# Routing an expert layer: raw rows turned and multiplied inside the output product, affinity parts on GpSimd, first fetches with the picked indices themselves

### What does this kernel compute?

```python
    h = h + jnp.einsum('bld,de->ble', merged, w_out[layer])       # L = 528 rows: 16 meta tokens, 512 of x
    h = h + expert_choice_ffn(rms_norm_2(h, g_ffn[layer]), w_router[layer], w_gate[layer],
                              w_up[layer], w_down[layer])
    return rms_norm_2(h, g_final)[:, N_META:]

def expert_choice_ffn(u, w_router, w_gate, w_up, w_down):
    cap = CAPACITY_FACTOR * L // N_EXPERTS                         # 66 tokens for each of 16 experts
    logits = jnp.einsum('bld,de->ble', u, w_router).astype(jnp.float32)
    aff = jax.nn.softmax(logits, axis=-1)
    top_aff, top_idx = lax.top_k(jnp.swapaxes(aff, 1, 2), cap)
    xs = jax.vmap(lambda ub, ib: ub[ib])(u, top_idx)
    hid = jax.nn.silu(jnp.einsum('becd,edf->becf', xs, w_gate)) * jnp.einsum('becd,edf->becf', xs, w_up)
    y = jnp.einsum('becf,efd->becd', hid, w_down) * top_aff[..., None].astype(u.dtype)
    return jax.vmap(lambda yb, ib: jnp.zeros((L, d), yb.dtype).at[ib.reshape(-1)].add(yb.reshape(-1, d)))(y, top_idx)
```

### Which lines change?

- TensorE turns the rows of `h` unscaled inside the output product, each half of the columns once it is updated, and multiplies them by the router's weights. The gains are multiplied into these weights beforehand, and the root of a row's mean square into its logits afterwards, when VectorE takes them out of the bank.
- The last four k tiles of the product's second half run with the row tiles outermost. Its upper parts have four buffers in place of two. ScalarE and VectorE take the turned halves out of their banks; ScalarE squares, and GpSimd makes the root, tile by tile.
- The three bfloat16 parts of the affinities are made by GpSimd, after the token rows; TensorE waits for them before the picks. Constants are set before the product, and the slots are counted from one, which leaves out two VectorE steps.
- Two experts' numbers are copied out first, not four, and the first four fetches read the picked numbers where they lie. The two first remainders of expert 0's weights are made with the others, after the first fetched rows.
- The router's weights are loaded without a wait for the last update of `h`. Buffers have new addresses (left out below).

```diff
-EARLY_SPLITS = 2
-EARLY = 4
+EARLY = 2
...
-            sp.wait_ge(h_upd, H_FFN)
             for dst, src in ((router_w[:, :, :], A["w_router_2"][0].rearrange("(k p) n -> p k n", p=P)),
...
-        def logits_pe(pe, t):
-            r = rows_of(t)
-            if t == 0:
-                pe.wait_ge(moe_in, MOE_CONST)
-            for k in range(KT):
-                last = pe.matmul(bank[5][0:r, t * EXPERTS:(t + 1) * EXPERTS], xT[:, k, t * P:t * P + r], router_w[:, k, :],
-                                 start=(k == 0), stop=(k == KT - 1))
-            if t == QT:
-                last.then_inc(rt_l, 1)
...
             last.then_inc(rt_st, 1)
+            pe.wait_ge(rt_p, 1)
             for e in range(EXPERTS):
                 pe.wait_ge(rt_oh, e + 1)
...
-        def route_dve(dve):
+        def route_ready_dve(dve):
             dve.wait_ge(moe_in, MOE_CONST)
+            dve.tensor_tensor(router_w[:, :, :], router_w[:, :, :], gains[:, GAIN[7], :].unsqueeze(2).broadcast_to([P, KT, EXPERTS]),
+                              ALU.mult).then_inc(gains_in, 1)
             dve_t.inc(dve.memset(logits[:, :, :], 0.0))
             dve_t.inc(dve.memset(slot_T[:, :, :], -1.0))
             dve_t.inc(dve.memset(ones_row[:, :], 1.0))
             for i in range(2):
                 step(dve, dve.tensor_copy(token_aff[:, :, :, i], token_no[:, i, :].unsqueeze(2).broadcast_to([P, T2, EXPERTS])))
+
+        def route_dve(dve):
             dve.wait_ge(rt_l, 1)
-            dve_t.inc(dve.tensor_copy(logits[:, 0:QT, :], bank[5][:, 0:QT * EXPERTS].rearrange("p (t n) -> p t n", n=EXPERTS)))
-            step(dve, dve.tensor_copy(logits[0:META, QT, :], bank[5][0:META, QT * EXPERTS:T2 * EXPERTS]))
+            dve.wait_ge(norm_sd, stat(7) + T2)
+            dve_t.inc(dve.tensor_tensor(logits[:, 0:QT, :], bank[4][:, 0:QT * EXPERTS].rearrange("p (t n) -> p t n", n=EXPERTS),
+                                        rstd[:, 0:QT].unsqueeze(2).broadcast_to([P, QT, EXPERTS]), ALU.mult))
+            step(dve, dve.tensor_scalar(logits[0:META, QT, :], bank[4][0:META, QT * EXPERTS:T2 * EXPERTS], rstd[0:META, QT:T2], None, ALU.mult))
...
-            dve.wait_ge(rt_a, 1)
-            rest = logits[:, :, :]
-            for i in range(2, PICKS):
-                step(dve, dve.tensor_copy(token_aff[:, :, :, i], rest))
-                if i < PICKS - 1:
-                    step(dve, dve.tensor_tensor(aff_rest[:, :, :], rest, token_aff[:, :, :, i], ALU.subtract))
-                    rest = aff_rest[:, :, :]
...
-            dve_t.inc(dve.tensor_scalar(n_above[:, 1:2], n_above[:, 0:1], -1.0, float(CAP), ALU.mult, ALU.add))
-            step(dve, dve.tensor_tensor_scan(count[:, :], ones_row[:, :], equal[:, :], 0.0, ALU.mult, ALU.add))
-            step(dve, dve.scalar_tensor_tensor(equal[:, :], count[:, :], n_above[:, 1:2], equal[:, :], ALU.is_le, ALU.mult))
+            step(dve, dve.tensor_tensor_scan(count[:, :], ones_row[:, :], equal[:, :], n_above[:, 0:1], ALU.mult, ALU.add))
+            step(dve, dve.scalar_tensor_tensor(equal[:, :], count[:, :], float(CAP), equal[:, :], ALU.is_le, ALU.mult))
             step(dve, dve.tensor_tensor(above[:, :], above[:, :], equal[:, :], ALU.add))
 
             step(dve, dve.tensor_tensor_scan(count[:, :], ones_row[:, :], above[:, :], 0.0, ALU.mult, ALU.add))
-            step(dve, dve.tensor_tensor(work[:, :], count[:, :], above[:, :], ALU.mult))
-            dve.tensor_scalar(work[:, :], work[:, :], -1.0, None, ALU.add).then_inc(rt_s, 1)
+            dve.tensor_tensor(work[:, :], count[:, :], above[:, :], ALU.mult).then_inc(rt_s, 1)
...
-                if e == EARLY + 1:
+                if e == EARLY:
...
+        def parts_pool(pool):
+
+            pool.wait_ge(rt_a, 1)
+            rest = logits[:, :, :]
+            for i in range(2, PICKS):
+                pool_t.inc(pool.tensor_copy(token_aff[:, :, :, i], rest))
+                pool.wait_ge(norm_ms, pool_t.value())
+                if i < PICKS - 1:
+                    pool_t.inc(pool.tensor_tensor(aff_rest[:, :, :], rest, token_aff[:, :, :, i], ALU.subtract))
+                    pool.wait_ge(norm_ms, pool_t.value())
+                    rest = aff_rest[:, :, :]
+            pool.sem_inc(rt_p, 1)
...
+        def ex_get_first(pool, e):
+            pool.wait_ge(ex_xt, e + 1)
+            pool.indirect_dma_start(xs[:, e % 2, :], None, u_dram[:, :],
+                                    bass.IndirectOffsetOnAxis(ap=pick_no[:, e:e + 1], axis=0)).then_inc(ex_x[e % 2], 16)
...
+        def w_out_upper(j):
+            return (w2_hi, w_out_hi)[j % SPLITS // SPLITS2][:, j % SPLITS2, :]
+
+        def w_out_pool(pool):
+            for j in range(KT):
+                if j < SPLITS:
+                    pool.wait_ge(br_mm, 2 * BR_SPLITS - SPLITS2 + min(j, 1) + 3)
+                else:
+                    pool.wait_ge(out_used, OUT_NAMES.index("w_out") * (KT - 1) + j - SPLITS + 1)
+                split2_pool(pool, "w_out", j, 0, SPLIT_BASE["w_out"] + j, w_out_upper(j))
...
+        def w_out_one(pe, n, k, t, w):
+            i, j = n * T2 + t, n * (KT // 2) + k // 2
+            if k == 0 and n == 0 and t in (0, QT):
+                pe.wait_ge(br_m, 2 * KT + 1 + t // QT)
+            if k == 0 and i >= 8:
+                pe.wait_ge(h_upd, H_X2 + i - 7)
+            first, last = output_mm(pe, bank[i % 8][0:rows_of(t), :], (merged_hi, merged_lo), w, k, t)
+            if k % 2 == 0 and j and t == (QT if n and k == KT - 2 else 0):
+                first.then_inc(out_used, 1)
+            if k == KT - 1:
+                last.then_inc(acc_done, 1)
+                if t == QT:
+                    pe.wait_ge(acc_done, H_ALL + (n + 1) * T2)
+                    pe.sem_inc(slot_free, 1)
+            elif k % 2 and t == QT:
+                last.then_inc(slot_free, 1)
...
+        def raw_bank(t, c):
+            return bank[2 + (c * T2 + t) % 2]
+
+        def raw_turn(pe, t, c):
+
+            r, n = rows_of(t), c * T2 + t
+            pe.wait_ge(h_upd, H_X2 + (n + 1 if n >= 2 else n + 3))
+            if n >= 2:
+                if n - 2 < T2:
+                    pe.wait_ge(x3_raw, 2 * QT + n - 1)
+                else:
+                    pe.wait_ge(norm_ev, 2 * norm_base(7) + n - 1 - T2)
+            for k in range(4):
+                last = pe.transpose(raw_bank(t, c)[:, k * P:k * P + r], h[0:r, t, (4 * c + k) * P:(4 * c + k + 1) * P], ident[0:r, 0:r])
+            last.then_inc(norm_tp, 1)
+
+        def raw_taken(t, c):
+            return x_part(xT, t, c), raw_bank(t, c)[:, :].rearrange("p (k n) -> p k n", k=4)[:, :, 0:rows_of(t)]
+
+        def logits_half(pe, t, c):
+            r = rows_of(t)
+            if c == 0:
+                pe.wait_ge(x3_raw, 2 * QT + t + 1)
+                if t == 0:
+                    pe.wait_ge(gains_in, 2)
+                    pe.wait_ge(h_upd, H_X2 + T2)
+            else:
+                pe.wait_ge(norm_ev, 2 * norm_base(7) + t + 1)
+            for k in range(4 * c, 4 * c + 4):
+                last = pe.matmul(bank[4][0:r, t * EXPERTS:(t + 1) * EXPERTS], xT[:, k, t * P:t * P + r], router_w[:, k, :],
+                                 start=(t == 0 and k == 0), stop=(k == KT - 1), skip_group_check=True)
+            if c and t == QT:
+                last.then_inc(rt_l, 1)
...
         def w_out_pe(pe):
 
-            def again(n, t):
-                if n == 0 and t in (0, QT):
-                    pe.wait_ge(br_m, 2 * KT + 1 + t // QT)
-                i = n * T2 + t
-                if i >= 8:
-                    pe.wait_ge(h_upd, H_X2 + i - 7)
-            output_pe(pe, "w_out", merged_hi, merged_lo, w2_hi, T2, lambda n, t: (n * T2 + t) % 8, H_ALL, again)
+            for k in range(KT):
+                w = w_out_weights(pe, 0, k)
+                for t in range(T2):
+                    w_out_one(pe, 0, k, t, w)
+            for k in range(KT // 2):
+                w = w_out_weights(pe, 1, k)
+                for t in range(T2):
+                    w_out_one(pe, 1, k, t, w)
+                for t in ((), (0, 1), (2, 3), (4,))[k]:
+                    raw_turn(pe, t, 0)
+            logits_half(pe, 0, 0)
+            logits_half(pe, 1, 0)
+            w = [w_out_weights(pe, 1, k) for k in range(KT // 2, KT)]
+            for t in range(T2):
+                for k in range(KT // 2, KT):
+                    w_out_one(pe, 1, k, t, w[k - KT // 2])
+                if t:
+                    raw_turn(pe, t - 1, 1)
+                if t < 3:
+                    logits_half(pe, t + 2, 0)
+                if t >= 2:
+                    logits_half(pe, t - 2, 1)
+            logits_half(pe, QT - 1, 1)
+            raw_turn(pe, QT, 1)
+            logits_half(pe, QT, 1)
+
+        def w_out_act(act):
+            act.preload_act_table_set(LN_EXP)
+
+            def square(t, c):
+                r, cols = rows_of(t), slice(c * D // 2, (c + 1) * D // 2)
+                act.wait_ge(h_upd, H_X2 + c * T2 + t + 1)
```

(123 more changed lines are left out.)

### What did one profiled run look like?

How to read it: one execution, slowest core, us unless ns; L and a number is a source line. 1 busy time by engine, 2 the same in 40 slices (tenths; PEclk the granted TensorE clock), 3 DMA queues, 4 the chain that set the end, 5 groups by cost and what they waited for, 6 DMA issues and landing times.

```text
span 2667.2 us, 36761 instructions
## 1 busy us (share of the span) xinstructions
PE 2433.9 (91%) x13767; PEld 1905.5 (71%) x13767; DVE 1331.1 (50%) x2003; ACT 906.1 (34%) x1691; POOL 1052.3 (39%) x992
## 2 busy tenths in 40 slices
PE   7999899999998988899997899979989899499995
PEld 5777688888576656788886788869978897345442
DVE  3344255334465774534444466650277541767674
ACT  3344322222221674322224234340255302145452
POOL 7554444443024006444444444426832374311211
PEclk8999999999999999999998999989999999599998
DMA  4111333333242001333322111113201122299997
GB/s 130 56 56 48 95 95 95 94 95 93 70 112 64 1 1 32 103 95 98 99 80 67 41 45 43 48 32 87 80 25 33 40 87 67 101 312 355 352 353 246
DMA packets 267867, 268.49 MB, mean 101 GB/s; under 512 B 13339, under 2 KB 198518, under 8 KB 267750
## 3 DMA queue, kind: packets, MB, share of 16 engines
q1 hardware_dynamic: 262998, 253.91, 30.0%
q0 software_dynamic: 4752, 12.98, 1.9%
HBM read 256.10 MB, written 10.75 MB: 100 GB/s over the span
## 4 chain that ended last, share of the span: by engine, by line
PE 77%; DVE 7%; ACT 6%; DMA 4%; issue 3%; POOL 2%; SPq 1%; POOLq 0%; DVEq 0%; ACTq 0%
PE psum L2629 16%; PE psum L2633 15%; PE psum L2632 15%; PE psum L2321 3%; PE psum L1542 3%; PE psum L2393 2%; PE psum L2459 2%; DMA ring_tile<-in_w_up 2%; PE psum L2279 2%; PE psum L882 2%; PE psum L2285 1%; PE psum L884 1%; PE psum L2284 1%; PE psum L883 1%; ACT probs_a L1382 1%
## 5 line engine op out<-in xcount | busy, mean ns | idle before, releaser
L2629 PE MATMUL psum<-x_hi,w_hi 128*128 128x264 f32 (+1 forms) x1536 | 525.9, 342 | 39.3 <-DVE x_lo L803 14.9
L2632 PE MATMUL psum<-x_lo,w_hi 128*128 128x264 f32 (+1 forms) x1536 | 515.6, 336 | 0.0
L2704 POOL TENSOR_TENSOR w_lo<-ring_tile,w_hi 128x1024 fp32r<-128x1024 f32 x128 | 307.4, 2402 | 382.8 <-ACT w_hi L2687 380.7
L841 POOL TENSOR_TENSOR w_hi<-ring_tile,one 128x256 fp32r<-128x256 f32 (+1 forms) x288 | 239.4, 857 | 519.0 <-PE psum L2633 463.6
L2629 PEld LDWEIGHTS psum<-x_hi,w_hi 128*128 128x128 f32 x1536 | 292.2, 190 | 77.2 <-issue 39.1
L2633 PE MATMUL psum<-x_hi,ring_tile_lo 128*128 128x264 f32 (+1 forms) x1088 | 340.2, 313 | 0.0
L2632 PEld LDWEIGHTS psum<-x_lo,w_hi 128*128 128x128 f32 x1536 | 292.8, 191 | 29.2 <-issue 1.2
L845 POOL TENSOR_TENSOR ring_tile_lo<-ring_tile,w_hi 128x256 fp32r<-128x256 f32 (+1 forms) x288 | 305.7, 1088 | 8.5
L2910 DVE TENSOR_TENSOR h<-psum,h 128x512 f32<-128x512 f32 x80 | 55.0, 692 | 337.4 <-PE psum L2633 270.1
L2687 ACT ACTIVATE w_hi<-ring_tile 128x1024 fp32r<-128x1024 f32 x128 | 134.9, 1056 | 251.7 <-PE psum L2633 240.9
L2633 PEld LDWEIGHTS psum<-x_hi,ring_tile_lo 128*128 128x128 f32 x1088 | 206.9, 190 | 11.8
(11 more groups left out here) (414 smaller groups left out, 4966.0 us busy)
## 6 DMA issues: line engine op xcount, KB each, us to landing
ring_tile<-in_mlp_w SPq DMA_DIRECT2D x128, 512.0 KB, 3.9
ring_tile<-in_w_gate SPq DMA_DIRECT2D x64, 512.0 KB, 7.1
ring_tile<-in_w_up SPq DMA_DIRECT2D x64, 512.0 KB, 6.9
ring_tile<-in_w_down SPq DMA_DIRECT2D x64, 512.0 KB, 7.6
ring_tile<-in_w_in SPq DMA_DIRECT2D x52, 512.0 KB, 3.8
ring_tile<-in_sb_w_qkv SPq DMA_DIRECT2D x24, 512.0 KB, 3.8
ring_tile<-in_nsa_w_kv SPq DMA_DIRECT2D x12, 512.0 KB, 3.7
ring_tile<-in_sb_w_o SPq DMA_DIRECT2D x8, 512.0 KB, 3.5
```

Of the source, the lines that this page charges most:

```text
L841: last = pool.tensor_tensor(hi[:, cols], raw[:, cols], one[:, :].broadcast_to([P, D // len(parts)]), ALU.mult)
L2629: upper = pe.matmul(dst, a_hi, b_hi, start=first, stop=False)
L2632: pe.matmul(dst, a_hi, b_lo, start=False, stop=False)
L2704: pool.tensor_tensor(lo, raw, hi.bitcast(F32), ALU.subtract).then_inc(split_w, 1)
```

### What were the times without the change?

| | us |
|---|---|
| median of 3 runs | 2660.07 |
| lowest, highest | 2659.35, 2671.87 |
| the profiled execution's own time | 2669.28 |
| its span | 2667.2 |
| PE busy in the span | 2433.9 |
| DVE, POOL, ACT busy in the span | 1331.1, 1052.3, 906.1 |

### What did the forecast say?

The prediction took one serial chain between output product and first fetched expert rows as the bound, with the expert loop shifting behind it; 15 + 5 + 1.5 + 4 - 1.2, about 24 us, gave 2636 us, range 2627 to 2645 us.

### Faster or slower?

Change in run time: -0.35%.

The changed kernel takes 2654.09 us (median of 16 runs, 2652.37 to 2658.09) against 2661.09 us before (16 runs, 2657.3 to 2671.87): a ratio of 0.9965, 95% interval 0.9956 to 0.9975. It is 7.0 us faster by the medians and about 9 us by the ratio (0.0035 x 2661), some 0.35 per cent. The prediction was 2636 us, with a range of 2627 to 2645 us.

What follows compares the result with a forecast made beforehand.

Steps and rivals of the forecast that it cites:

- expected no wait: Ahead of the first pick: GpSimd's token rows and affinity parts end near 2284 us, the pick comes near 2288 us.
- Moved work: Turning and logits go inside the output product, squares, root and scaling overlap: last logits near 2263, not 2278.04 us; 15 us.
- Parts on GpSimd: Between logits and copied turned affinities: casts for the parts leave the 8.2 us path, some 3.5 us stay; 5 us gained.
- Small steps: Ahead of the first pick: two small VectorE steps and three one-hots go; 1.5 us gained.
- Direct fetch: Ahead of the first fetch: the copied index, costing 4.09 us, goes; 4 us gained.
- First remainder given back: First weight remainder is no longer made early, which loses about 1.2 us.
- The expert loop shifts as a whole: Expert loop, TensorE busy 196.3 of 200 us, DMA queues full: an earlier start shifts it and the end, its work unchanged.

### Why was the prediction wrong?

The direction was right and the size was not: 24 us were forecast, and 7.0 us by the medians (9 us by the ratio) were measured, a change within half a per cent, which had been given a chance of 0.04. The main cause of the gain is that the turning and the logits moved into the output product: from the product's first matmul to the logits it took 85.5 us before and 74.9 us after. The main cause of the missing part is that VectorE and GpSimd work at the same moments and hold each other up. With GpSimd's token rows held back until the softmax was done, and VectorE's one-hots until the first fetch was issued, the stretch from the product's first matmul to the first expert's fell from 118.87 us to 112.00 us, and the kernel took 2646.24 us in place of 2654.09 us (0.9935 of the kernel before in place of 0.9965). The prediction asked of GpSimd only when its queue would end (2284 us forecast, 2282.9 us measured, ahead of the picks as it said) and expected no wait; it left out what each engine does to the other while both run. That is the step that failed: the 5 us of the parts and the 4 us of the fetch came out as 0.8 us and 0.6 us. In the profiles, step by step:

- **Moved work, 15 us forecast, 10.7 us measured.** That squares, root and scaling leave the path was right. Mis-sized was the length of the product, which was to end some 7.5 us later and ended 12.4 us later (71.00 us in place of 58.57 us). First, turning and logits were put at about 11 us of TensorE, half of 21.95 us; the granted clock of 0.56 on that row gives 12.3 us, and 12.6 us were measured at a clock of 1.00. Second, two more weight buffers let GpSimd go on splitting while VectorE made the last remainder of the merged rows, which took 2.28 us in place of 0.71 us; TensorE waited 3.88 us in place of 2.31 us. With the split held back the wait was 2.31 us again, though the median stayed at 2654.12 us. Third, the granted clock fell to 0.72 over 6.2 us behind the wait, with 20 matmuls in place of 27, which cost 1.5 us. The longer wait of 1.6 us belongs to the change. The fall of the clock does not need it: the same fall, 20 matmuls at 0.72, came behind a wait of 2.31 us in the kernel before with only its fetch changed. Whether the longer wait makes it likelier is open.
- **Parts on GpSimd, 5 us forecast, 0.8 us measured.** The casts did leave VectorE, and GpSimd made the parts 10 us ahead of the picks, as forecast. But the casts of 2.32 us and 2.96 us, which were read as a cost, were waits already: each lay beside a GpSimd multiplication of token rows, and the cast beside none took 0.28 us. Taking them off VectorE did not take the multiplications away. Earlier roots let these start with the softmax, whose steps of 0.24 us had met an idle GpSimd before, and two of them took 2.27 us and 2.44 us. With the token rows held back until the softmax was done they took 0.24 us each, the path from logits to affinities 3.21 us (some 3.5 us were forecast), and the kernel took 2649.99 us. No run held back the token rows in the kernel before with the casts left on VectorE, so how much of this needs the move to GpSimd is not shown.
- **Small steps, 1.5 us forecast, 1.4 us measured.** Right.
- **Direct fetch, 4 us forecast, 0.6 us measured.** The 4.09 us of the copy were read as its cost. They were time in which GpSimd did not get its turn beside VectorE's one-hots, and the issue met the same wait: 5.94 us in the changed kernel, 4.72 us in the kernel before with only the copy taken out, where the rows came 1.1 us earlier. With the one-hots held back by some 0.2 us the issue took 1.18 us, and the rows were turned 6.81 us after the picked numbers, 3.4 us sooner than the 10.22 us of before.
- **First remainder given back, 1.2 us.** Right (2.50 us and 3.72 us).
- **The expert loop shifts as a whole.** Right, as far as profiles tell: from the first expert's first matmul to the end it took 343.6 us before, 342.5 us after, 344.5 us with two of the waits gone, and between 342.5 us and 346.6 us over all kernels profiled, with no order by how early the experts start.

Of the 11.8 us that the stage missed, the two waits gave back 6.9 us together; the longer wait at the product's start, the fall of the clock and the price of the turning and logits are 1.6 us each, or nearly.

Not settled: the stage is 12.2 us shorter in the profiles and the medians differ by 7.0 us. The kernel before, with a direct fetch, showed the stage at 131.4 us once more, so the 12.2 us are not one odd profile. Both of these profiles come from executions in the upper half of the runs (2669.28 us and 2666.71 us); none was taken near 2658 us, where some runs lie. Those runs had the higher mean granted clock: of 17 executions of the kernel before, the three below 2660 us had 0.964 to 0.967, the seven above 2667 us 0.960 to 0.963. In which stage they gain it is not known.

### What carries over to other kernels?

The duration of a VectorE or GpSimd row holds only for what the other engine did at that moment: a 66-element copy of 4.09 us, beside others of 0.2 us in the same trace, is a wait, and taking the copy out moves the wait to the next instruction. When work moves to GpSimd or its start moves earlier, lay its rows beside VectorE's critical ones at the new times, and sum again with the overlaps. A wait that delays GpSimd by 2 us until a short chain on VectorE is done can be worth more than the work that was moved: here it shortened the stage by 3.5 us, where moving the parts had shortened it by 0.8 us.

### What did the hardware show that was not expected?

- A softmax step of 80 elements a partition (0.24 us alone) took 2.27 us and 2.44 us when a GpSimd multiplication of 2.35 us and 2.37 us had started 0.2 us or less ahead of it. The loss is the other instruction's whole rest, not a share.
- The nine rounds of maxima were not touched: they took 0.70 us each beside the same multiplications, as before. The Trainium skill (SBUF — State Buffer, section "Who interferes with whom") states that a VectorE instruction with at most one SBUF input, outside the two-port modes, does not contend with GpSimd; the trace agrees with 0.70 us.
- A wait of 0.2 us decided the fetch: with the one-hots that much later, the issue took 1.18 us in place of 5.94 us, and a second one 1.26 us while the one-hots ran on (5.45 us for 13, against 5.44 us). The same section of the Trainium skill states that the order of issue decides who blocks; 5.94 us against 1.18 us would agree, but by the recorded starts the one-hots are ahead both times, so the order itself is not shown. The same section of the Trainium skill also reports that `tensor_tensor` did not stall GpSimd's DMAs, and infers why; here an indirect one beside such operations took 5.94 us, and the measurement decides.
- The granted clock at the start of the product fell to 0.72 behind a wait of 2.31 us in two runs (the kernel before with the direct fetch, and the changed one with all three waits taken away) and stayed at 1.00 behind the same wait in two others (the kernel before, and the changed one with the split held back alone). In the run without the three waits it fell again inside the product, to 0.75 over 6.5 us; TensorE had been busy for 14.50 of 14.50 us ahead of that, and its last work before it was short pieces, the turning of 16 rows and half of the logits of two tiles. The other profiles of the changed kernel show the same pieces at 1.00.
